# Four full-size and four half-size experts in alternation, in place of three and five

## The edit

Four positions are light in place of five: the light ones are now 1, 3, 5 and 7, the heavy ones 0, 2, 4 and 6. `RANK` is changed with it: position 0 keeps rank 0, the heavy positions 2, 4 and 6 take ranks 1, 2 and 3, and the light positions take ranks 4 to 7. `HEAVY`, the number of ranks whose limit is 128 tokens, goes from 3 to 4; the fourth rank's limit was 64 tokens.

```diff
-RANK = (0, 3, 4, 1, 5, 6, 2, 7)
-LIGHT = (1, 2, 4, 5, 7)
+RANK = (0, 4, 1, 5, 2, 6, 3, 7)
+LIGHT = (1, 3, 5, 7)
 HEAVY = NE - len(LIGHT)
```

## The program it belongs to

```python
logits = hf @ w_router                       # 256 x 8
top_val, top_idx = lax.top_k(logits, 2)
gates = softmax(top_val)
# for each expert e, for the tokens xb that chose it:
#   y = (silu(xb @ w_gate[e]) * (xb @ w_up[e])) @ w_down[e]     # 1024 -> 3584 -> 1024
# out[t] = sum over its two experts of gate * y
```

## Baseline

| | before |
|---|---|
| median of 3 runs | 1971.61 us (1971.54 to 1971.95) |
| profiled execution | 1971.95 us, span 1970.2 us |
| granted TensorE clock, mean | 0.976 |
| busy TensorE / VectorE / ScalarE | 94% / 76% / 62% |
| DMA, mean over the span | 260 GB/s |

### Its profile

One profiled execution on the slowest core, in us unless ns is written; L12 is line 12 of the kernel. 1 busy time (PEld: TensorE's weight loads), 2 busy tenths in 40 slices (PEclk: granted clock), 3 DMA queues, 4 the chain that ended last, 5 costly groups with the idle time before them and its releaser, 6 DMA issues.

```text
span 1970.2 us, 22319 instructions
## 1 busy us (share of the span) xinstructions
PE 1843.0 (94%) x9119; PEld 1525.2 (77%) x9119; DVE 1493.1 (76%) x1430; ACT 1220.4 (62%) x1267; POOL 170.4 (9%) x130
## 2 busy tenths in 40 slices
PE   5999999999998899988969999999999999999994
PEld 4788878888987688877758887877888777888873
DVE  4655565454679754468678889999989999998996
ACT  4555555333653444335546778888778888877883
POOL 2311000000233210022120000000000000000000
PEclk9999999999999999989988999999999999999997
DMA  8334345545432465445255999999999999999991
GB/s 285 130 134 157 136 137 210 204 155 187 155 128 86 150 220 185 150 142 178 86 191 226 377 358 402 409 413 409 402 365 365 410 409 411 409 398 356 380 409 72
DMA packets 154316, 511.61 MB, mean 260 GB/s; under 512 B 4334, under 2 KB 8672, under 8 KB 139872
## 3 DMA queue, kind: packets, MB, share of 16 engines
q1 hardware_dynamic: 151888, 502.91, 67.2%
q0 software_dynamic: 1424, 4.59, 0.8%
q10 hardware_dynamic: 896, 2.62, 0.4%
HBM read 509.05 MB, written 1.05 MB: 259 GB/s over the span
## 4 chain that ended last, share of the span: by engine, by line
PE 66%; DVE 20%; DMA 7%; ACT 4%; issue 3%; POOL 1%; DVEq 0%; SPq 0%; ACTq 0%; POOLq 0%
PE PS L434 18%; PE PS L436 18%; PE PS L435 18%; DVE WLB L1822 7%; DVE WLX L1822 6%; DMA ring<-in_moe_w_down 5%; PE PS L1096 1%; PE PS L1097 1%; ACT WHB L1222 1%; PE PS L877 1%; ACT WHX L1222 1%; DMA ring<-in_w_mem_kv 1%; PE PS L1027 1%; PE PS L1029 1%; DVE AR L2205 1%
## 5 line engine op out<-in xcount | busy, mean ns | idle before, releaser
L1822 DVE TENSOR_TENSOR WLB<-ring,WHB 128x2048 fp32r<-128x2048 f32 (+1 forms) x344 | 645.4, 1892 | 122.2 <-ACT WHB L1222 121.7
L1222 ACT ACTIVATE WHB<-ring 128x2048 fp32r<-128x2048 f32 (+1 forms) x344 | 532.6, 1560 | 320.8 <-PE PS L436 282.4
L1822 DVE TENSOR_TENSOR WLX<-ring,WHX 128x2048 fp32r<-128x2048 f32 (+1 forms) x216 | 468.4, 2189 | 54.2 <-ACT WHX L1222 54.0
L1222 ACT ACTIVATE WHX<-ring 128x2048 fp32r<-128x2048 f32 (+1 forms) x216 | 393.2, 1837 | 161.0 <-PE PS L436 124.4
L434 PE MATMUL PS<-WHB,XH 128*128 128x512 f32 (+1 forms) x640 | 258.8, 404 | 12.1 <-DVE XL L1871 6.9
L436 PE MATMUL PS<-WHB,XL 128*128 128x512 f32 (+1 forms) x640 | 251.0, 392 | 0.0
L435 PE MATMUL PS<-WLB,XH 128*128 128x512 f32 (+1 forms) x640 | 250.5, 391 | 0.0
L2652 POOL TENSOR_TENSOR SM<-SM,MH 128x8 f32<-128x8 f32 (+3 forms) x28 | 38.7, 1388 | 1374.1 <-DVE SM L1835 1374.1
L434 PEld LDWEIGHTS PS<-WHB,XH 128*128 128x128 f32 x640 | 122.9, 192 | 40.7 <-issue 12.1
L436 PEld LDWEIGHTS PS<-WHB,XL 128*128 128x128 f32 x640 | 122.5, 191 | 26.2
L435 PEld LDWEIGHTS PS<-WLB,XH 128*128 128x128 f32 x640 | 123.2, 192 | 23.3
(11 more groups left out here) (403 smaller groups left out, 3444.9 us busy)
## 6 DMA issues: line engine op xcount, KB each, us to landing
ring<-in_moe_w_gate SPq DMA_DIRECT2D x56, 2048.0 KB, 11.0
ring<-in_moe_w_up SPq DMA_DIRECT2D x56, 2048.0 KB, 11.2
ring<-in_moe_w_down SPq DMA_DIRECT2D x56, 2048.0 KB, 11.8
ring<-in_w_in SPq DMA_DIRECT2D x13, 2048.0 KB, 8.1
ring<-in_hg_w_in SPq DMA_DIRECT2D x8, 2048.0 KB, 8.3
ring<-in_da_w_in SPq DMA_DIRECT2D x6, 2048.0 KB, 8.0
ring<-in_w_gate SPq DMA_DIRECT2D x5, 2048.0 KB, 8.0
ring<-in_w_up SPq DMA_DIRECT2D x5, 2048.0 KB, 7.9
```

Of the source, the lines that this page charges most:

```text
L1222: e.activation(hi, src, ACT.Copy).then_inc(s_hi, 1)
L1822: e.tensor_tensor(lo, src, hi.bitcast(F32), ALU.subtract).then_inc(s_lo, 1)
```

## Measured

Slower: a run takes 0.85% more time than it did.

The changed kernel took 1989.03 us (median of 4 runs, 1987.43 to 1989.39) against 1971.78 us (1971.54 to 1972.76) before: a ratio of 1.0085, 95% interval 1.0067 to 1.0102, or 17 us slower. The predicted range ended at 1986.0 us. The profiled execution after took 1987.21 us with a span of 1985.4 us, 15.2 us more than the span before.

A forecast was written before the change was run, and what follows sets the result against it. It took TensorE to bound heavy stretches and weights to bound light ones behind light ones. Three pairs of 227.3 us add 12 us, of which it took 11 us: 1982.6 us, range 1976.5 to 1986.

The forecast's parts named there:

- The main cause: Expert stage: a fourth heavy expert costs time, as TensorE is busy 114.49 of 115.7 us in a heavy stretch.
- The floor of a light expert: Light stretch behind a light one: weights bound it, TensorE busy 102.4 of 107.1 us, transfers at 411 GB/s.
- Number, not order: Six expert stretches: priced by kind and neighbour, 669.7 us before, 681.9 us as alternating light and heavy.
- the size of a pair: Light plus heavy stretch after the change: about 111.6 + 115.7 = 227.3 us, three pairs in all.
- The part that was to come back: Heavy expert behind one lone light one: may start with a fuller ring, so 11 us taken of 12.
- the 681.9 us of the sum: Six stretches after the change: three pairs of 227.3 us, 12 us more than the 669.7 us before.
- The strongest counter case: Six stretches: ring refills, pairs take 223.8 us, 1969 us with idle trimmed; within 0.2% had chance 0.06, faster 0.02.

## Looking back

### Why the prediction was right in direction and too low in size

A heavy expert takes up to 128 tokens and three matmuls for each weight tile, a light one up to 64 tokens and two. A stretch is the time from one copy into the tile POT to the next, about one expert; the six from the first copy to the seventh are those in which experts changed their kind.

**The main cause.** The forecast said that one more heavy expert makes the kernel slower because TensorE is the bound in a heavy expert and the stream of weights is the bound in a light one. The first held outright, the second by a small margin (next paragraph). One more expert with a third matmul is the cause of the slowdown: with the third matmul of every weight tile left out in one heavy expert, and all its other work kept, the kernel took 1974.4 us, against 1988.0 us for the changed kernel and 1972.6 us for the kernel before on the same chip: 13.6 of the 15.5 us went. At 0.23 us from one matmul to the next, the 168 extra matmuls of an expert are about 39 us of TensorE. Only a third of it shows: without them the weights set the pace of that expert's stretch, with transfers at 410 GB/s and the split on VectorE busy for 106.0 of 108.8 us, while TensorE stood idle for 9.7 us.

**The floor of a light expert.** The forecast called the weights' transfers the bound where two light experts stand in a row. With half of the bytes left out of those two experts' loads, their stretches went from 107.1 and 107.9 us to 104.0 and 105.6 us. So it is right by 2 to 3 us; behind it most likely stands VectorE's split, busy for 102.1 of the 104.0 us, which no run made cheaper. In the kernel before, these two stretches had 411 GB/s at a DMA share of 1.02. The Trainium skill (HBM Reference, section Specifications (TRN2)) says that a core which streams alone reaches about 425 GB/s, above its share of about 358 GB/s when its neighbour streams too. The trace agrees: its 411 GB/s lie between the two, near the first.

**Number, not order.** The forecast priced the stretches by kind and let the order cost nothing. With three heavy experts placed at other positions the kernel took 1973.5 us, a ratio of 1.0005 (0.9995 to 1.0015) to before. With four, two of them side by side, it took 1986.4 us, near the 1988.0 us of the alternation.

**The step that failed: the size of a pair.** The forecast took a light and a heavy stretch as 227.3 us, which makes the six 12.2 us longer than before, and then counted only 11 us of it, as a heavy expert behind a lone light one would start with more of its weights loaded. In the two traces of the changed kernel the six stretches took 685.0 and 684.0 us, 15.3 and 14.3 us more than before. Both terms were too low.

- The part that was to come back did not come. With the clock at 1.00 a heavy stretch behind a lone light expert took 115.72, 115.75 and 115.78 us, and 115.7 us behind two light ones. What neighbours of different kinds gain from each other was in the price already: a heavy stretch behind a heavy one takes 124.15 us and a light one behind a light one 107.0 us, 231 us together, while the pairs of the changed kernel take 227.1 to 229.7 us.
- Both heavy stretches that the price was taken from had the clock at 1.00. A heavy stretch behind a light one has two lengths, 115.7 us and 117.3 us, and the longer one has a granted clock of 0.99. TensorE waits for VectorE where a light expert ends, in most cases for 1.11 to 1.17 us. In the five traces of kernels that differ only in the order and the kinds of their experts there are 12 such seams with this wait: behind 5 of them the clock fell to 1.2 GHz for 3 to 4 us, and behind neither of the two in the trace of the kernel before. That this trace held no fall was luck. Where TensorE is the bound a fall costs 1.6 us. In a light expert behind a light one a fall (0.98) costs next to nothing, as one with a clock of 1.00 took 107.4 us, between 107.0 and 108.0 us with a fall. In the first trace of the changed kernel one heavy stretch in three was longer, in the second two.

With the falls taken out (1.6 us each) the second trace is at 680.8 us and the first at 683.4 us, around the 681.9 us of the sum: at full clock the pair was priced rightly, and the light stretches only scatter (110.8 to 112.6 us behind a heavy one in all traces). The forecast missed the median by 6.4 us. In the first trace some 4.2 us of this stand in the six stretches: 1.2 us that did not come back, 1.7 us in the heavy stretches, nearly all one fall, and 1.3 us in the light ones. Another 1.8 us is that this execution, 1987.2 us, ran below the median of the others; no trace shows where those were longer.

**The range was too narrow.** The forecast's range reached 3.4 us above its value. The kernel before, unchanged, ran from 1968.3 to 1976.0 us in 19 runs. The first copy into POT alone moved by 2.1 us between the traces before and after, behind work that the change leaves as it was.

**What stays open.** The two comparisons gave 17.3 us (interval 13.2 to 20.1) and 15.5 us (12.4 to 18.9). The sum of 12.2 us, with falls of the clock at 5 in 12 for one more heavy stretch, gives about 13 us, if the kernel before has them at the same rate in its other runs. Whether the other 2.5 to 4.3 us are more than the spread of the runs can't be said from them. Why the clock falls behind one wait and not behind another of the same length was not settled.

**The strongest counter case.** The forecast's way to no loss was that each pair would run at the sum of TensorE's busy times, 223.8 us. No pair of the changed kernel did: the least was 227.1 us. TensorE stayed idle for 2.1 to 2.8 us of each light stretch, where the chain of waits that ended last still runs through a load of weights of 11 to 13 us, and for 1.1 to 1.3 us of each heavy one, nearly all at the seam.

### What to carry to other kernels

Price a change in work by stretch and by what bounds each stretch: 39 us of matmuls cost some 13 to 17 us here, because the rest ran under weights that had to be loaded and split anyway. Where neighbours of different kinds share a ring, take the price from pairs as they stand in the trace, and don't add the overlap again. Before you copy a stretch's length from one trace, look at its granted clock: where falls come and go between executions, one without a fall gives the shorter of two lengths.

### What the runs showed of the hardware

A short wait, 1.11 to 1.17 us, was followed at 5 of 12 seams by 3 to 4 us at 1.2 GHz and at the others by none. At two seams of one execution, one with a fall and one without, TensorE's busy time ahead of it was the same to 0.04 us of 2. Each fall cost 1.6 us where TensorE was the bound.

The Trainium skill (TensorE: Matmul & The Clock Gate, section What's actually happening) says that the clock has two levels, 1.2 and 2.4 GHz, and that the lower one belongs to an engine that has been idle. The trace agrees on the levels: the matmuls were 0.43 us apart at the lower, where one window has a granted clock of 0.50, and 0.23 us at the upper. Of idleness it shows, ahead of these falls, the one wait of 1.11 to 1.17 us, and behind 7 of 12 such waits the clock stayed up.
